# The key stage of a sparse-attention layer: VectorE's order inside a tile step, and a group's key moves spread over three steps

### What does this kernel compute?

```python
h = rms_norm(x, norm1_g[l]) * (1.0 + sc1) + sh1
proj = h @ w_in
u, q, kc, vc, ksl, vsl, kw, vw, g = jnp.split(proj, splits, axis=-1)
k_cmp = rms_norm(compress_blocks(kv4(kc), *cmp_k), kc_gain)
v_cmp = compress_blocks(kv4(vc), *cmp_v)
k_sel = rms_norm(kv4(ksl), ks_gain)      # per head of 64
k_win = rms_norm(kv4(kw), kw_gain)
```

### Which lines change?

In each step VectorE first takes the sum of the squared keys (`dve_ss`), then normalises the tile of x three ahead, and then inverts the root and multiplies (`dve_kn`). `dve_kt`, which ran all three moves of a group in step 4q+5, now runs one in each of the steps 4q+5, 4q+6 and 4q+7. GpSimd's stores of the window keys and values of the group move to step 4q+7, and two steps are added at the end of the stage's loop for the last group.

```diff
-    STEPS = NT + 6
+    STEPS = NT + 8
-    def dve_k(e, s):
-        b, n = banks[4 + s % 2], 2 if window(s) else 1
+    def dve_ss(e, s):
+        n = 2 if window(s) else 1
         t = kst[s % 2]
         e.wait_ge(a_ks, s + 1)
         if s >= 2:
             e.wait_ge(a_kr, s - 1)
         e.tensor_reduce(out=t[:, 0, 0:2 * n], in_=sq[:, 0:n, :].rearrange("p a (h d) -> p (a h) d", d=64), axis=AX.X, op=ALU.add).then_inc(v_kss, 1)
+
+    def dve_kn(e, s):
+        b, n = banks[4 + s % 2], 2 if window(s) else 1
+        t = kst[s % 2]
         e.wait_ge(a_kr, s + 1)
...
-    def dve_kt(e, q):
+    def dve_kt(e, q, part):
+
         e.wait_ge(p_kt, 4 * q + 4)
-        for g in range(2):
+        if part < 2:
+            g = part
             r = slice(g * 64, (g + 1) * 64)
             e.tensor_scalar(out=m.KT[g][r, q * 512:(q + 1) * 512], in0=kt_banks(q)[0][r, :], scalar1=cols[r, 40:41], scalar2=None,
                             op0=ALU.mult).then_inc(v_kt, 1)
+            return
         if q >= 2:
             e.wait_ge(d_kw[q % 2], 16 * (q // 2))
         n = 128 * n_win(q)
-        if q % 2 == 0 and cmp_done(4, 4 * q + 5):
-            e.wait_ge(a_kc, cmp_done(4, 4 * q + 5))
+        if q % 2 == 0 and cmp_done(4, 4 * q + 7):
+            e.wait_ge(a_kc, cmp_done(4, 4 * q + 7))
         e.tensor_scalar(out=kwst[q % 2][:, 0:n], in0=kt_banks(q)[1][:, 0:n], scalar1=cols[:, 41:42], scalar2=None, op0=ALU.mult).then_inc(v_kt, 1)
...
         for s in range(STEPS):
+            if s < NT:
+                dve_ss(e, s)
             if s + 3 < NT:
                 dve_x(e, s + 3)
             if s < NT:
-                dve_k(e, s)
+                dve_kn(e, s)
...
-            if s % 4 == 1 and 0 <= (s - 5) // 4 < NG:
-                dve_kt(e, (s - 5) // 4)
+            if s % 4 and 0 <= (s - 5) // 4 < NG:
+                dve_kt(e, (s - 5) // 4, s % 4 - 1)
...
         for s in range(STEPS):
-            if s % 4 == 1 and 0 <= (s - 5) // 4 < NG:
+            if s % 4 == 3 and 0 <= (s - 5) // 4 < NG:
                 q = (s - 5) // 4
```

### What does the profiler show before the change?

How to read it: one execution, slowest core, us unless ns; L and a number is a source line. 1 busy time by engine, 2 the same in 40 slices (tenths; PEclk the granted TensorE clock), 3 DMA queues, 4 the chain that set the end, 5 groups by cost and what they waited for, 6 DMA issues and landing times. The chain is left out here.

```text
span 2996.1 us, 46361 instructions; the slowest of 8 cores (2975.8 to 2996.1 us)
## 1 busy us (share of the span) xinstructions
PE 2525.6 (84%) x13652; PEld 1123.1 (37%) x13652; DVE 1276.4 (43%) x2820; ACT 1705.6 (57%) x2499; POOL 171.0 (6%) x168
## 2 busy tenths in 40 slices
PE   6398888885695689999999999999887577999998
PEld 1144444442353234344433444444332233333333
DVE  1255555553775322131321332233445345665665
ACT  0355555553121589999999999999885222111111
POOL 0000000001111000000000000000000020121110
PEclk8688888887797799999999999999998789999999
DMA  5998888884593110110101000000010361121202
GB/s 155 195 208 180 189 192 180 188 190 104 175 263 84 15 27 1 27 21 7 25 1 25 23 21 3 21 21 18 18 27 17 76 196 35 43 69 45 57 1 113
DMA packets 284612, 243.72 MB, mean 81 GB/s; under 512 B 208498, under 2 KB 241778, under 8 KB 284051
## 3 DMA queue, kind: packets, MB, share of 16 engines
q1 hardware_dynamic: 266420, 197.60, 27.4%
q0 software_dynamic: 17952, 43.15, 6.2%
HBM read 194.34 MB, written 25.45 MB: 73 GB/s over the span
## 5 line engine op out<-in xcount | busy, mean ns | idle before, releaser
L1678 ACT ACTIVATE PT<-bk 128x1024 bf16<-128x1024 f32 x1168 | 1138.0, 1024 | 152.2 <-PE bk L1546 94.7
L1546 PE MATMUL bk<-MQ,KT 128*128 128x512 bf16 x2176 | 654.1, 381 | 24.9 <-DVE MQ L1771 16.1
L1565 PE MATMUL bk<-PT,Vsel 128*128 128x512 bf16 x2176 | 641.6, 379 | 12.3 <-DVE osb L1714 10.0
L481 PE MATMUL bk<-Wkv,xT 128*128 128x512 bf16 (+1 forms) x1024 | 245.4, 392 | 114.9 <-DVE kn L686 58.4
L1565 PEld LDWEIGHTS bk<-PT,Vsel 128*128 128x128 bf16 x2176 | 207.8, 97 | 283.3 <-issue 43.2
L1981 ACT ACTIVATE rst<-bk 128x512 f32<-128x512 f32 x128 | 76.3, 597 | 410.7 <-PE bk L1930 375.2
L1546 PEld LDWEIGHTS bk<-MQ,KT 128*128 128x128 bf16 x2176 | 163.2, 97 | 260.5 <-issue 210.1
L1945 PE MATMUL bk<-W2b,hid 128*128 128x512 bf16 x1024 | 241.5, 378 | 20.4 <-DVE x L2050 17.2
L1730 DVE TENSOR_SCALAR rsc<-bk 128x1 f32<-128x1 f32 x128 | 19.9, 156 | 547.0 <-PE bk L1588 546.9
L1930 PE MATMUL bk<-hT,W1b 128*128 128x512 bf16 x1024 | 225.2, 379 | 11.3 <-ACT rst L1981 7.5
L2050 DVE TENSOR_TENSOR x<-bk,x 128x512 f32<-128x512 f32 x256 | 176.3, 691 | 79.9 <-PE bk L1945 62.6
(11 more groups left out here) (210 smaller groups left out, 2669.4 us busy)
## 6 DMA issues: line engine op xcount, KB each, us to landing
Woutb<-xr SPq DMA_DIRECT2D x128, 512.0 KB, 4.9
wring<-w_ada POOLq DMA_DIRECT2D x16, 1024.0 KB, 7.5
w2st<-w_ff SPq DMA_DIRECT2D x32, 512.0 KB, 3.2
W1b<-w_ff POOLq DMA_DIRECT2D x8, 1024.0 KB, 9.1
x<-xr SPq DMA_DIRECT2D x16, 512.0 KB, 5.7
out<-x SPq DMA_DIRECT2D x16, 512.0 KB, 2.6
Woutb<-w_ada SPq DMA_DIRECT2D x2, 2048.0 KB, 15.3
wst<-w_ada SPq DMA_DIRECT2D x2, 2048.0 KB, 17.6
```

What stands on the lines that cost most here:

```text
L481: e.matmul(o, lhsT=xT[q % 2][:, k, c0:c0 + 128], rhs=m.Wkv[:, k, 256:256 + n], start=(k == 0), stop=False)
L1546: mm = e.matmul(o, lhsT=lk, rhs=MQ[p][g][:, s_ // 16, :], start=True, stop=(mk is None))
L1565: mm = e.matmul(OB[g], lhsT=lv, rhs=PT[n % NPT][:, g * 512:(g + 1) * 512], start=(idx == 0), stop=(idx == nb - 1))
L1678: e.activation(out=PT[n % NPT][:], in_=SC[n % 2][:], func=AF.Exp).then_inc(a_e, 1)
```

### How fast was the old version?

| | |
|---|---|
| time, median of 3 runs | 3008.5 us (3001.15 to 3012.58) |
| profiled execution, its own time | 2997.13 us |
| its span on the slowest core | 2996.1 us |
| PE busy in the span | 2525.6 us (84%) |
| ACT busy | 1705.6 us (57%) |
| DVE busy | 1276.4 us (43%) |
| first and last start of the product `kn` | 116.9 and 707.6 us |
| L481, projection of the keys, 1024 matmuls | 245.4 us busy, 114.9 us idle before |
| L669, normalisation of x, 128 | 96.4 us busy, 753 ns each |

### What was predicted before the run?

TensorE was taken to set the pace in the key stage (about 600 us), losing chiefly its wait for kn. Gains of 56 and 21 us less 29 us of longer latency net 48 us: 2961 us, range 2925 to 2997.

### What happened to the run time?

New time over old: 1.0338, so slower.

The kernel became slower: 3118.38 us, the median of 4 runs (3097.35 to 3154.78), against 3010.54 us before. The ratio is 1.0338, with a 95% interval of 1.0279 to 1.0397, which is 84 to 120 us. The forecast was 2961 us. A median here is of all executions of a kernel, while each ratio and its interval leave out those that ran longer with the cores of one die at a lower granted clock.

What follows compares the result with a forecast made beforehand.

Steps and rivals of the forecast that it cites:

- the list of what the change moves: VectorE's chain before the projection L481 loses a KT move (0.76 us), window move (about 0.35) and root wait (0.65): 1.75 us a group.
- The strongest way to the other side: Every step's product sits on TensorE's path: 0.45 us in all 128 steps, 58 us; 3010 us, or 3025; no own chance given.
- the 29 us set against the gain: Normalisation between sum and product lengthens a tile's latency by about 0.45 us, expected to show in two steps of a group.
- Removing TensorE's wait for the product: Before the projection L481, TensorE's 58.4 us wait for kn in 32 waits shrinks by 1.75 us a group, 56 us.
- window move of 0.35 us: VectorE's move of the window keys, about 0.35 us, counted as removed from the chain ahead of TensorE's projection L481.
- a near limit: DMA engines busy 0.91 and L481 waiting 14.8 us for transposed input make a stage much more than 10% shorter unlikely.
- The 21 us for slow projections that become fast: Eight matmuls behind the kn wait take 3.20 us instead of 1.89; half becoming fast gives 0.65 us each, 21 us.

### Why was the prediction wrong?

**The main cause of the loss is the store of the window values, which the change issues two steps later.** ScalarE may write a group's window values only when the store of two groups before, from the same one of two buffers, has landed, in step 4q+8 for the store of group q. Before, GpSimd issued that store in step 4q+5; now it waits for the last of the three spread moves, in step 4q+7, although the store needs nothing of them. ScalarE then waited 176 us in 30 waits (median of the cores; 5.4 us before), and since its root stands behind the copy, the product and the next projection waited too. With this store alone put back to step 4q+5, the rest of the change kept, the key stage fell from 668 to 598 us (588 before) and the time from a ratio of 1.0338 (1.0279 to 1.0397) to one of 1.0016 (0.9962 to 1.0069). The old kernel with this store alone made late had a stage 55 us longer and a ratio of 1.0131 (1.0055 to 1.0206). So the late store is enough for a loss, and together with the rest of the change it cost 70 us of the stage.

**The step that failed: the list of what the change moves.** The prediction priced VectorE's instructions one by one and gave the moved stores no term, as they take no engine time that matters. A store's cost here is when it frees its buffer. One step is left for the store where three were. The time that it takes to land does not decide by itself: it landed in a median of 3.5 us before, 5.3 us in the changed kernel and 5.4 us with the store early (all cores), and in the last of these ScalarE never waited for it.

The Trainium skill, *DMA: Bandwidth & Descriptors*, section "Anatomy of one DMA — SWDGE (gpsimd) path", gives such a DMA a fixed cost of about 2.0 us, most of it the receipt of the write, and a semaphore wait that is served by the issuing sequencer. The trace comes near the first at its best, 1.8 us, and shows 5.3 us in the median in this busy stage; the measurement decides. It agrees with the second: GpSimd, which issues the stores, stood idle 19.42 us until the window move had ended, and only then issued the store of the window keys and behind it that of the window values.

**The strongest way to the other side was also the wrong one.** It priced 3010 us, or up to 3025 with later transposes, by a longer latency of each tile on TensorE's path. The mean time from the last of a tile's projection matmuls to the end of its product (median of the cores) was 4.75 us before, 4.63 with the new order alone and 4.12 with the changed kernel's store early. It did not grow, so the 29 us set against the gain were not lost there. In the changed kernel it was 6.1 us, and 6.1 us as well in the old kernel with the store late: that growth is the store's. That the new order alone came out near the old kernel's time, as this rival said, is no proof of it, as its latency was not there.

**Removing TensorE's wait for the product: right in mechanism, and near in size once the store was out of the way.** The prediction took 56 us off the wait of 58.4 us. (Its window move of 0.35 us is that of half the groups; the other half move four times as many columns in 0.75 us.) In the changed kernel as it stood the wait stayed at 59.3 us, because the late store fed it; with the store early it was 8.9 us, 50 us less. The root's wait fell from 81.4 to 1.8 us.

**The gain was then taken by two waits that the sum did not hold.** With the store early, TensorE's second layer of the block MLP waited 32.3 us in 7 waits, 4.6 us each, for the third move of a group: the two share a bank, and the spread puts that move two steps later. And TensorE's wait for transposed input rose from 13.6 to 50.0 us. The prediction named the transposes as a near limit but laid it to the busy share of the DMA engines. The share hardly moved (0.845 before, 0.875 with the store early). Part of what moved is when VectorE normalises. In the old order it ran the normalisation ahead of its wait for the squares; in the new one it waits for the squares first. Two stretches of the timeline show it at the same place of the stage, where the squares come late behind the block MLP. The kernel before (core 3):

```profile
517.87 0.75 DVE L669 TENSOR_SCALAR xn<-Woutb,xst 128x1024 bf16<-128x1024 f32 x1 [0.18 <-DVE xst L665]
...
518.85 1.80 SPq L442 DMA_TRANSPOSE xT<-xn  x1
...
525.92 0.42 DVE L677 TENSOR_REDUCE kst<-sq 128x4 f32<-128x256 f32 x1 [7.30 <-ACT sq L585]
```

The changed kernel with the store early (core 6):

```profile
524.89 0.42 DVE L677 TENSOR_REDUCE kst<-sq 128x4 f32<-128x256 f32 x1 [7.22 <-ACT sq L585]
...
525.56 0.75 DVE L669 TENSOR_SCALAR xn<-Woutb,xst 128x1024 bf16<-128x1024 f32 x1 [0.18 <-DVE xst L665]
...
526.54 1.26 SPq L442 DMA_TRANSPOSE xT<-xn  x1
```

In both, VectorE is idle for 7 us. Before, the normalisation stands ahead of that hole and is done 7 us before the sum; now it stands behind it, and so do the transpose and the next load, which wait for it. A wait of VectorE for the squares that delayed no input (106 us before) became one that does (199 us). With the new order alone, TensorE's wait for input rose from 13.6 to 56.6 us, and the normalised tile was finished less than 7 us ahead of its projection in 47 of 120 tiles, against 14 before (medians of the cores). So the new order by itself bought nothing: alone it measured 1.0023 (1.0000 to 1.0046).

The order is not the whole of it. With the moves spread and the store early but VectorE's order as before, the wait for input was still 39.5 us, and such late tiles were 31. The order's share there is 50.0 less 39.5 us, and 19 us of the stage; what makes the other 26 us was not isolated. That kernel is nevertheless the one that gained: 0.9944 (0.9909 to 0.9979), with a key stage of 579 us.

**The 21 us for slow projections that become fast: right in mechanism, and paid back at another place.** With the store early, the wide projections of the keys (512 columns) took 162 us of the stage in place of 178, and 13 of the 80 took over 2.5 us in place of 24. But the compressed branch's projection took 125 us in place of 111. It comes right behind the block MLP's second layer, and there it took 5.7 us on the mean of 56, against 3.62 us before: TensorE stands still for 4.6 us ahead of it, and in one such stretch the granted clock was 0.63 where it was 1.00 without the hole, so nearer the lower of its two levels (1.2 and 2.4 GHz). With the window move put first, hole and slowing both went (3.62 us, 110 us in all). The spread's wait so cost some 14 us beyond its 32. In sum TensorE's busy time in the stage was 492 us before and 492 us with the store early, at a granted clock of 0.86 and 0.87; with the old order on top it was 479 us at 0.89, which is where that kernel's gain comes from, as its idle time was 100 us against 96 before. In the changed kernel it was busy for 514 us at 0.84: of the 80 us that the stage grew, 58 are TensorE's longer idle time (96 to 154 us) and 22 its slower matmuls.

**What stays open.** The stage times are of one profiled execution each, and the new order alone, profiled twice, gave 598 and 593 us; so the 9 us of the best kernel are small against that, and its gain rests on its ratio. Between the profiled executions the median core took 87 us longer: 80 in the stage, 2 ahead of it and 4 behind it. The ratio says 84 to 120 us; what the other executions lost beyond that was not traced. Removing TensorE's wait for the window move shortened the stage by 11 us but not the time, which the intervals of 0.2 to 0.5% can't settle. What that wait costs in the changed kernel itself, with the store still late, was not run. No run kept the root hidden with the normalisation ahead of the wait for the squares, and the part of the later input that stays with the old order has no cause shown.

### What carries over to other kernels?

When a move or a store changes its step, list who waits for it besides the one that reads it: the engine that refills the same buffer, and whatever shares its bank. Here a store that takes 1 us to issue, tied to moves that it did not need, cost 70 us of the stage, more than the 50 us of TensorE's wait that the rest of the change saved. An instruction that feeds the input is best placed ahead of its engine's wait for late data: with the normalisation behind that wait, TensorE's wait for input went from 13.6 to 56.6 us, and hiding 75 us of another wait of VectorE gave nothing. And price a hole in TensorE with the matmuls right behind it: 4.6 us of waiting made the next sixteen take 5.7 us in place of 3.6.

### What I had not expected of the hardware

The landing time of a small store (33 to 132 KB) issued by GpSimd varied with everything that shared the stage: a median of 3.5 us before, 4.2 us when only it was late, 5.3 us in the changed kernel and 5.4 us with the store early again (all cores), with 1.8 to 2.0 us at best and 11.9 us at most. Neither its lateness nor the DMA engines' busy share in the stage (0.845, 0.79, 0.75 and 0.875) orders these; what does was not found.
